# Low parts of the down projections' operands by an accumulating DMA instead of a VectorE subtraction

**Profiler page.** How to read it: one execution, slowest core, us unless ns; L and a number is a source line. 1 busy time by engine, 2 the same in 40 slices (tenths; PEclk the granted TensorE clock), 3 DMA queues, 4 the chain that set the end, 5 groups by cost and what they waited for, 6 DMA issues and landing times.

```text
span 2719.7 us, 47230 instructions
## 1 busy us (share of the span) xinstructions
PE 2579.7 (95%) x17816; PEld 2420.9 (89%) x17816; DVE 1717.0 (63%) x3029; ACT 1182.5 (43%) x2273; POOL 358.8 (13%) x406
## 2 busy tenths in 40 slices
PE   6999999999888899999989999999998898999998
PEld 6999998998557899999979999987785697999997
DVE  7666676112656866666786676763866578666666
ACT  5444443323542454444464444433245526444453
POOL 4000000433411200000010000003147221000000
PEclk9999999999999899999989999998999998999998
DMA  3323322233394132222212232121130621222221
GB/s 112 104 93 114 110 67 66 65 114 115 103 313 147 43 108 85 64 78 86 93 38 88 78 94 92 61 66 46 44 106 13 154 62 55 86 78 81 90 82 51
DMA packets 260221, 241.03 MB, mean 89 GB/s; under 512 B 13520, under 2 KB 234944, under 8 KB 260032
## 3 DMA queue, kind: packets, MB, share of 16 engines
q1 hardware_dynamic: 260032, 238.47, 28.6%
HBM read 223.46 MB, written 14.98 MB: 88 GB/s over the span
## 4 chain that ended last, share of the span: by engine, by line
PE 86%; issue 4%; ACT 4%; POOL 3%; DVE 2%; DMA 2%; SPq 0%; POOLq 0%; DVEq 0%; ACTq 0%
PE ps L1723 39%; PE ps L1733 23%; PE ps L1654 12%; PE ps L1664 2%; PE ps L1814 2%; PE ps L1827 1%; PE ps L1804 1%; POOL wl L732 1%; PE ps L1857 1%; PE ps L1887 1%; POOL xbl L755 1%; PE ps L1871 1%; PE ps L1778 1%; PE ps L1908 1%; DMA raw<-in_ffn_w_up 1%
## 5 line engine op out<-in xcount | busy, mean ns | idle before, releaser
L1723 PE MATMUL ps<-xbh,wh 128*128 128x320 f32 x1392 | 432.8, 311 | 18.2 <-issue 18.2
L1723 PE MATMUL ps<-xbl,wh 128*128 128x320 f32 x1392 | 432.0, 310 | 0.0
L1723 PE MATMUL ps<-xbh,wl 128*128 128x320 f32 x1392 | 431.3, 310 | 0.0
L1723 PE MATMUL ps<-xbl,whx 128*128 128x320 f32 x1008 | 311.7, 309 | 0.0
L1723 PE MATMUL ps<-xbh,whx 128*128 128x320 f32 x1008 | 311.6, 309 | 0.0
L1723 PE MATMUL ps<-xbh,wlx 128*128 128x320 f32 x1008 | 311.6, 309 | 0.0
L732 POOL TENSOR_TENSOR wl<-raw,wh 128x1024 fp32r<-128x1024 f32 x56 | 141.0, 2519 | 1155.6 <-ACT wh L873 1155.6
L1309 DVE SCALAR_TENSOR_TENSOR xres<-xres,ps 128x640 f32<-128x640 f32 x160 | 131.3, 820 | 240.9 <-PE ps L1733 240.9
L1723 PEld LDWEIGHTS ps<-xbh,wh 128*128 128x128 f32 x1392 | 264.7, 190 | 19.1 <-issue 19.1
L1723 PEld LDWEIGHTS ps<-xbl,wh 128*128 128x128 f32 x1392 | 264.6, 190 | 0.0
L1723 PEld LDWEIGHTS ps<-xbh,wl 128*128 128x128 f32 x1392 | 264.4, 190 | 0.0
(11 more groups left out here) (318 smaller groups left out, 5603.2 us busy)
## 6 DMA issues: line engine op xcount, KB each, us to landing
raw<-in_ffn_w_gate SPq DMA_DIRECT2D x44, 1024.0 KB, 5.4
raw<-in_ffn_w_up SPq DMA_DIRECT2D x44, 1024.0 KB, 5.4
raw<-in_ffn_w_down SPq DMA_DIRECT2D x64, 512.0 KB, 3.5
a_kc<-in_cache_a_k SPq DMA_DIRECT2D x16, 1024.0 KB, 5.8
a_vc<-in_cache_a_v SPq DMA_DIRECT2D x16, 1024.0 KB, 5.2
raw<-in_ffn_w_down SPq DMA_DIRECT2D x16, 768.0 KB, 4.2
raw<-in_a_w_in SPq DMA_DIRECT2D x24, 512.0 KB, 3.8
raw<-in_b_w_in SPq DMA_DIRECT2D x16, 512.0 KB, 3.8
```

What stands on the lines that cost most here:

```text
L1723: mm = nc.tensor.matmul(ps[:, bank, 0:TH], w[:, k, :], xb[:, x, k, :], start=starts and k == 0 and i == 0, stop=k == KH - 1 and i == 2, sk ...
```

**Starting point.**

| | before |
|---|---|
| median of 3 | 2721.99 us (2721.1 to 2727.05) |
| the profiled execution | 2721.76 us, span 2719.7 us |
| TensorE busy, granted clock | 2579.7 us (95%), 0.968 |
| VectorE busy | 1717.0 us (63%) |
| ScalarE busy | 1182.5 us (43%) |
| GpSimd busy | 358.8 us (13%) |
| DMA queue of SyncE | 238.47 MB, 28.6% of 16 engines |
| one low part on VectorE (line 1230, wlx from raw and whx) | 685 ns mean |
| one high part on ScalarE (line 912, whx from raw) | 618 ns mean |
| one addition of a down step's result (line 1309) | 820 ns mean |

**Computes.**

```python
def swiglu(x, wg, wu, wd):
    return (jax.nn.silu(x @ wg) * (x @ wu)) @ wd

def half_ffn_block(x, wg, wu, wd, g, b):
    return layer_norm(ALPHA * x + 0.5 * swiglu(x, wg, wu, wd), g, b)

def reference(...):
    for layer in range(DEPTH):            # DEPTH = 2
        xp = half_ffn_block(xp, *ffn1)    # prompt tokens
        xs = half_ffn_block(xs, *ffn1)    # sample tokens
        ...                               # mixer A or B, layer norm
        xp = half_ffn_block(xp, *ffn2)
        xs = half_ffn_block(xs, *ffn2)
```

**Patch.** The low parts of the down operands of the first four sets (32 in each block, 128 in all) are made in another way. After the high part, ScalarE writes the negated operand, rounded to fp32r, into the low buffer; then a DMA that GpSimd issues adds the raw operand, in SBUF, onto it. VectorE does nothing for these operands. TensorE and the loads that reuse a raw buffer wait for the landing of that DMA, by one semaphore per column d; the low parts that VectorE still makes keep their own count.

```diff
--- before.py
+++ after.py
@@ -135,6 +135,17 @@
     for q in range(OPS):
         a, x, j = operand[q]
         last_use[load_down(x, j) if a >= 2 else load_pair(a, x)] = q
+
+    by_dma = [q for q in range(OPS) if operand[q][0] == 2 and operand[q][1] < SETS - 1]
+
+    def lo_no(f, q):
+
+        return (OPS - len(by_dma)) * f + sum(1 for x in range(q + 1) if x not in by_dma)
+
+    def low_ready(f, q):
+
+        a, g, d = operand[q]
+        return (d_lo[d], 16 * ((SETS - 1) * f + g + 1)) if q in by_dma else (f_lo, lo_no(f, q))
 
     with ExitStack() as ctx:
         def sb(name, shape, dt=F32, c=ctx):
@@ -258,6 +269,7 @@
         f_snap, f_c11, f_c12, f_c22, f_c21 = (sem(n) for n in ("f_snap", "f_c11", "f_c12", "f_c22", "f_c21"))
         silu_done, h_done, h_hi, h_lo = (sem(n) for n in ("silu_done", "h_done", "h_hi", "h_lo"))
         f_dn, f_c12a = sem("f_dn"), sem("f_c12a")
+        d_neg, d_lo = sem("d_neg"), [sem(f"d_lo{d}") for d in range(KD)]
         t_done, th_ready, tl_ready = (sem(n) for n in ("t_done", "th_ready", "tl_ready"))
         x_in = sems("x_in")
         ln_in = sem("ln_in")
@@ -535,9 +547,13 @@
 
                 def space(load):
                     if load >= 2:
-                        sp.wait_ge(f_lo, OPS * f + last_use[load - 2] + 1)
+                        for q in range(last_use[load - 2] + 1):
+                            if q in by_dma and load_down(*operand[q][1:]) == load - 2:
+                                sp.wait_ge(*low_ready(f, q))
+                        if last_use[load - 2] not in by_dma:
+                            sp.wait_ge(*low_ready(f, last_use[load - 2]))
                     elif f == 2:
-                        sp.wait_ge(f_lo, OPS * (f - 1) + last_use[LOADS - 2 + load] + 1)
+                        sp.wait_ge(*low_ready(f - 1, last_use[LOADS - 2 + load]))
                     else:
                         sp.wait_ge(w_lo[load], (a_out + A_OUT if f == 1 else b_out + B_OUT) + 1)
 
@@ -619,7 +635,7 @@
 
             sp.wait_ge(tab_built, 2)
             ffn(0, 2)
-            sp.wait_ge(f_lo, OPS)
+            sp.wait_ge(f_lo, lo_no(0, OPS - 1))
             wa = io["a_w_in"][0].rearrange("(k p) c -> p k c", p=P)
             with sp.Fori(0, A_Q + 2) as i:
                 load_tiles(wa, i + a_in, i)
@@ -661,7 +677,7 @@
                 load_tiles(wo, i + a_out, i)
             ffn(1)
             ffn(2)
-            sp.wait_ge(f_lo, 3 * OPS)
+            sp.wait_ge(f_lo, lo_no(2, OPS - 1))
 
             wb = io["b_w_in"][0].rearrange("(k p) c -> p k c", p=P)
             q0, k0, v0, i0 = 0, D, D + KV * DH, D + 2 * KV * DH
@@ -755,6 +771,11 @@
                     nc.gpsimd.tensor_tensor(x_block(xbl, k), x_res(k), x_block(xbh, k).bitcast(F32),
                                             ALU.subtract).then_inc(xl_ready, 1)
 
+            def add_raw(f):
+                for n, q in enumerate(by_dma):
+                    pool.wait_ge(d_neg, len(by_dma) * f + n + 1)
+                    nc.gpsimd.dma_start(low_of(q).bitcast(F32), weights_of(f, q), accum_op=ALU.add).then_inc(d_lo[operand[q][2]], 16)
+
             def constants_b():
 
                 nc.gpsimd.memset(same_t[:], 0.0).then_inc(const_b, 1)
@@ -819,6 +840,7 @@
 
             x_low_blocks(0)
             constants_b()
+            add_raw(0)
             for s in range(2):
                 split_low(s, a_in, KD)
             x_low(KD)
@@ -836,7 +858,9 @@
             normalise(0)
             steps(a_out, A_OUT, KD, None)
             x_low_blocks(2 * KD)
+            add_raw(1)
             x_low_blocks(3 * KD)
+            add_raw(2)
             for s in range(2):
                 split_low(s, b_in, KD)
             x_low(4 * KD)
@@ -863,6 +887,7 @@
             normalise(1)
             steps(b_out, B_OUT, KD, None)
             x_low_blocks(5 * KD)
+            add_raw(3)
 
 
         @block.scalar
@@ -910,6 +935,8 @@
                 elif f:
                     act.wait_ge(mm_done[(q - 3) // 2], (a_out + A_OUT if f == 1 else b_out + B_OUT) + 1)
                 nc.scalar.activation(high_of(q)[:, 0:tiles_of(q), :], weights_of(f, q), ACT.Copy).then_inc(f_hi, 1)
+                if q in by_dma:
+                    nc.scalar.activation(low_of(q), weights_of(f, q), ACT.Copy, scale=-1.0).then_inc(d_neg, 1)
 
             def high_diff(f, i):
                 act.wait_ge(t_done, 4 * f + i + 1)
@@ -1216,7 +1243,7 @@
                 s1, s2, s3, s4 = (sum_of(f, kind, dp, i) for i in range(4))
                 dve.wait_ge(f_raw[load % 2], raw_count(f, load))
                 if f or dp:
-                    dve.wait_ge(f_lo, OPS * f + op_pair(kind, dp, 0) - 2)
+                    dve.wait_ge(f_lo, lo_no(f, op_pair(kind, dp, 0)) - 3)
                 nc.vector.tensor_tensor(s1, a21, a22, ALU.add).then_inc(f_s, 1)
                 nc.vector.tensor_tensor(s3, a11, a21, ALU.subtract).then_inc(f_s, 1)
                 dve.wait_ge(f_s, n + 1)
@@ -1225,6 +1252,8 @@
                 nc.vector.tensor_tensor(s4, a12, s2, ALU.subtract).then_inc(f_s, 1)
 
             def low(f, q):
+                if q in by_dma:
+                    return
                 dve.wait_ge(f_hi, OPS * f + q + 1)
                 k = tiles_of(q)
                 nc.vector.tensor_tensor(low_of(q)[:, 0:k, :], weights_of(f, q), high_of(q)[:, 0:k, :].bitcast(F32),
@@ -1693,7 +1722,7 @@
                         bank = 6 + kind
                     wh_, wl_ = high_of(q), low_of(q)
                     starts = j in (0, 1, 5) or (dp == 0 and j == 3)
-                    pe.wait_ge(f_lo, OPS * f + q + 1)
+                    pe.wait_ge(*low_ready(f, q))
                     if j == 0 and no >= 2:
                         pe.wait_ge(f_c21, no - 1)
                         if kind == 0 and dp % 2 and dp > 1:
```

**Predicted.** TensorE was taken to set the pace, 28.16 us of down steps per set. With a landing time of 5 us, a 5.9 us stall times 16 sets adds 94 us to 2722: 2816 us, range 2750 to 2890.

**Outcome.** The kernel now needs 7.0% more time.

The changed kernel takes 2914.43 us (2912.93 to 2916.02) against 2722.49 us: a ratio of 1.0702, 95% interval 1.0683 to 1.0721, 192 us slower. Predicted were 2816 us, at most 2890.

What follows compares the result with a forecast made beforehand.

Steps and rivals of the forecast that it cites:

- The subtraction that went away: VectorE's 128 subtractions, some 0.69 us each, are not on TensorE's path; removing them shortens nothing by itself.
- the chain: Per set: late buffer release, late down load, ScalarE, second transfer, up load, VectorE, then TensorE's fifth down step; stall 5.9 us.
- the two loads on the chain: Down load lands 3.5 to 4 us after issue, the next up load takes 5.4 us, both from the earlier profile.
- the slow clock behind the waits: The forecast has no term for it; each set's cost is only the stall of TensorE, 5.9 us.
- first wait: Before the second down step: ScalarE reaches the Silu of step 6 at 175.4+Y instead of 175.13; no stall priced there.
- The landing time: Y, from the end of ScalarE's negation to the transfer's landing, estimated at 5 us; within 2 us nothing would be lost.
- The formula of the prediction: Stall per set at TensorE's fifth down step is 2Y-4.1 us: Y of 3 gives 30 us in all, 7 gives 158.
- column 1 is negated: In the set at 175.09 us, operand 1 is copied at 166.90 and negated by about 169.0, with two negations ahead.

**Why the direction was right and the size wrong.**

The subtraction that went away was off the path, as argued: with negations, transfers and both repairs in place (a third raw buffer for one load, and VectorE draining before it goes to the next operand) the kernel took 2719.86 us, level with the kernel before, though VectorE had 81 us less work. What costs the 192 us is the late release of the raw buffers. TensorE waits twice in each of 16 sets, 3.25 us for ScalarE behind one load and 4.80 us for VectorE behind the next, and runs at 1.2 GHz for some microseconds after each wait. The prediction had the chain right and failed in its size: it priced the two loads on the chain at their old durations (13.65 us measured, 9.3 put in), and it put the slow clock behind the waits at nothing (2.16 us a set).

Point by point:

- **The chain was the right one.** The prediction followed it from the transfer to a late load, to ScalarE in order, to the next transfer, to the up load, to VectorE in order, to TensorE before the fifth down step. The chain of waits of the kernel after has these links, and with VectorE draining first, which cuts one of them, the kernel took 2804.38 us: 110 us back, 16 x 6.9, where the second wait and the slow clock behind it are 4.80 + 2.16 = 6.96.
- **Its first wait was overlooked in the sum.** Only the fifth step was priced. By the prediction's own terms ScalarE came to the result that the second step waits for at 180.4 us (175.4 + 5), 1.8 us after the first step ends (175.09 + 3.52 = 178.6); measured is a wait of 3.25 us. It adds nothing to the delay at the fifth step, which hangs on the chain, and neither does the slow clock behind it. It is what is left when VectorE drains first: 84 us, 5.3 a set.
- **The landing time was right, in part by luck.** The estimate was 5 us from the end of the negation. Measured are 4.6 us (column 1) and 5.65 us (column 5). The reason given was that the transfer also reads its destination; but with pieces of 2 KB the accumulation landed 3.8 to 3.9 us after its issue, near the 3.4 to 3.6 of a plain copy, and only with the pieces of 512 B 5.2 to 5.3. The formula of the prediction, twice this time less 4.1 us, gives 6.2 us a set with them, against the 5.9 that was forecast.
- **The loads were priced as if they ran alone: the term that was mis-sized.** 3.5 to 4 us were put in for the down load and 5.4 for the up load, their durations in the kernel before. Beside the transfers they took 5.80 and 7.85 us, 4.35 us more than the 3.9 and 5.4 of the sum. The transfers of the columns issued just before are still on their way when these loads start. With the transfers of columns 6 and 7 held back until the up load had landed, it took 5.38 us and the kernel 2850.25 us, 64 us less. For the down load this was not tried apart. The Trainium skill, page "DMA: Bandwidth & Descriptors", section "Issuing engines are not separate DMA queues", says that DMAs of different issuing engines run on the same 16 DMA engines and interleave. The trace agrees: while the up load runs beside the transfers, the share of the DMA engines is 1.21 at 152 GB/s; once the transfers have landed, it is 1.00 at 324 GB/s.
- **The slow clock was left out.** After the second wait the four down steps take 16.24 us instead of 14.08. With TensorE merely held for 4.4 us at that place in the kernel before, the kernel became 103.5 us slower, 6.5 us a set, 2 us of them beyond the wait. With a hold of 0.82 us the clock stayed at 1.00. The Trainium skill, page "TensorE: Matmul & The Clock Gate", Part 1, says that an idle TensorE is set back to 1.2 GHz; the granted clock of 0.50 after the wait of 4.80 us agrees.

The sum closes. At the fifth step a set is 8.05 us of waits and 1.76 us of slow clock late, 9.8 us, where 5.9 were forecast. The loads add 4.35 us to the forecast, the landings 0.25 and the gaps before the loads are issued 0.15. On the other side column 1 is negated 0.4 us earlier in the set than put in, and ScalarE and VectorE take 0.45 us less on the chain (2.2 and 4.1 us, put in at 2.5 and 4.3). That makes 9.8. Then come 2.16 us of slow clock behind the second wait: 12.0 us, 16 times, 192 us. Of the 98 us that the prediction fell short, about 62 (16 x 3.9) are this longer chain, which is the loads more than anything else, and 35 (16 x 2.16) the clock behind the second wait.

ScalarE's 128 extra copies are not a cause: with the negations alone the kernel took 2719.23 us. Nor is traffic alone: 128 transfers of the same size beside the unchanged computation gave 2722.43 us, although down loads next to them landed up to 1.7 us later. There the loads were slowed less than in the changed kernel; but with both repairs, with all the transfers and an up load that still took 7.0 us, nothing was lost either. The late release is what costs, and the slowed loads make it cost more: with the up load left alone 128 of the 192 us stay.

**What to carry to other kernels.**

A transfer that reads a buffer holds it until it lands, so moving work from an engine to a DMA must be priced at every reuse of the buffer: landing time plus reload, in the order in which the engines wait. Price a load at the time when the new transfers are also in flight, not at its duration in the old profile, and add the slow clock to TensorE's waits of several microseconds (here 2 us a set behind waits of 4.4 us). When the engine that is relieved is not on the chain, even a perfect repair only brings back the old time.

**What the runs showed of the hardware that was not expected.**

- An accumulating transfer of 256 KB in 512 pieces of 512 B took 528 packets and landed in 5.2 to 5.3 us; as a plain copy of the same pieces it took 80 packets and 3.4 to 3.6 us; accumulating with 128 pieces of 2 KB it took 144 packets and 3.8 to 3.9 us. The copy was packed into larger packets, the accumulation was not, and the size of the pieces mattered more than the adding. Part of it is the issue: GpSimd was busy for 1.28 us with each of the 512-piece accumulations, 0.75 us with the plain copy and 0.86 us with the 128-piece accumulation.
- TensorE's loss after a wait does not follow from its length. In 16 sets with a hold of 4.42 to 4.48 us the four steps behind it took 15.65 to 17.01 us, 1.6 to 2.9 more than without a wait. With the third raw buffer alone one wait of 1.84 us was followed by 15.85 us and one of 2.68 us by 14.32. A hold of 0.82 us left the granted clock at 1.00.
